# Four gate rows of an mLSTM spread over the partitions by selector matmuls in place of DMAs through DRAM

**Trace summary.** How to read it: one execution, slowest core, us unless ns; L and a number is a source line. 1 busy time by engine, 2 the same in 40 slices (tenths; PEclk the granted TensorE clock), 3 DMA queues, 4 the chain that set the end, 5 groups by cost and what they waited for, 6 DMA issues and landing times.

```text
span 1484.1 us, 29687 instructions
## 1 busy us (share of the span) xinstructions
PE 1390.0 (94%) x11842; PEld 1330.5 (90%) x11842; DVE 840.3 (57%) x1277; ACT 525.0 (35%) x856; POOL 109.5 (7%) x155
## 2 busy tenths in 40 slices
PE   5799999888999999999999899996899999999997
PEld 4799899778999999999998688883899999999997
DVE  5355368555566666632344688887446666664221
ACT  4333535334323232322234456564243232322110
POOL 0122112102000000000100100100010000000000
PEclk9999999779999999999999999997899999999999
DMA  5554474211222222322225687873123222323220
GB/s 197 91 135 103 142 151 115 73 48 57 86 88 96 89 95 85 121 92 97 76 75 194 161 288 205 272 236 108 44 85 100 88 95 85 99 95 125 97 89 22
DMA packets 46940, 170.81 MB, mean 115 GB/s; under 512 B 6206, under 2 KB 7534, under 8 KB 46618
## 3 DMA queue, kind: packets, MB, share of 16 engines
q1 hardware_dynamic: 38506, 143.51, 29.0%
q0 software_dynamic: 8368, 26.38, 8.9%
HBM read 158.35 MB, written 11.51 MB: 114 GB/s over the span
## 4 chain that ended last, share of the span: by engine, by line
PE 86%; DVE 4%; ACT 4%; issue 3%; DMA 2%; POOL 1%; DVEq 0%; ACTq 0%; POOLq 0%
PE ps L520 56%; PE ps L571 14%; PE ps L693 2%; PE ps L922 2%; PE ps L940 1%; PE ps L1029 1%; PE ps L876 1%; ACT w_hi L1098 1%; PE ps L1005 1%; PE ps L925 1%; PE ps L735 1%; PE ps L934 1%; DMA qb<-q_rows 1%; PE ps L709 0%; PE ps L1000 0%
## 5 line engine op out<-in xcount | busy, mean ns | idle before, releaser
L520 PE MATMUL ps<-h_hi,w_hi 128*128 128x260 f32 x1616 | 459.4, 284 | 5.5 <-DVE h_lo L1566 5.0
L1557 DVE TENSOR_TENSOR w_lo<-raw,w_hi 128x1024 fp32r<-128x1024 f32 (+1 forms) x189 | 244.6, 1294 | 386.7 <-ACT w_hi L1098 386.7
L520 PE MATMUL ps<-h_hi,w_lo 128*128 128x260 f32 x1616 | 458.0, 283 | 0.0
L520 PE MATMUL ps<-h_lo,w_hi 128*128 128x260 f32 x1616 | 456.5, 282 | 0.0
L520 PEld LDWEIGHTS ps<-h_hi,w_hi 128*128 128x128 f32 x1616 | 305.5, 189 | 7.3 <-issue 4.4
L520 PEld LDWEIGHTS ps<-h_lo,w_hi 128*128 128x128 f32 x1616 | 305.5, 189 | 0.1
L520 PEld LDWEIGHTS ps<-h_hi,w_lo 128*128 128x128 f32 x1616 | 305.4, 189 | 0.0
L1098 ACT CAST w_hi<-raw 128x1024 fp32r<-128x1024 f32 (+1 forms) x189 | 208.3, 1102 | 227.9 <-PE ps L520 217.4
L520 PE MATMUL ps<-a_lo,w_hi 128*128 128x260 f32 x704 | 199.0, 283 | 0.0
L520 PE MATMUL ps<-a_hi,w_hi 128*128 128x260 f32 x704 | 198.7, 282 | 0.0
L520 PE MATMUL ps<-a_hi,w_lo 128*128 128x260 f32 x704 | 198.7, 282 | 0.0
(11 more groups left out here) (381 smaller groups left out, 2090.0 us busy)
## 6 DMA issues: line engine op xcount, KB each, us to landing
raw<-in_w_ffn SPq DMA_DIRECT2D x88, 512.0 KB, 3.5
raw<-in_w_down SPq DMA_DIRECT2D x32, 704.0 KB, 4.0
k_pages<-in_cache_k SPq DMA_DIRECT2D x32, 512.0 KB, 4.5
v_pages<-in_cache_v SPq DMA_DIRECT2D x32, 512.0 KB, 7.1
raw<-in_w_rec_in SPq DMA_DIRECT2D x29, 512.0 KB, 5.4
raw<-in_w_att_kv SPq DMA_DIRECT2D x24, 512.0 KB, 5.6
raw<-in_w_rec_out SPq DMA_DIRECT2D x8, 512.0 KB, 3.8
raw<-in_w_att_q SPq DMA_DIRECT2D x8, 512.0 KB, 3.5
```

The costliest lines, as they stand in the source:

```text
L520: ins = TE.matmul(half(bank, h), w_part[:, buf, w], m_part[:, k_at + k, h * HALF:(h + 1) * HALF], start=start, stop=stop)
L1557: V.tensor_tensor(w_lo[:, n % 2, 0:nk * P], raw[:, n % RAW, 0:nk * P], w_hi[:, n % 2, 0:nk * P].bitcast(F32), ALU.subtract).then_inc(lo_sp ...
```

**Old kernel.**

- time, median of 3: 1487.21 us (1485.72 to 1490.17)
- the profiled execution: 1485.72 us, span 1484.1 us
- TensorE matmul busy: 1390.0 us, 94% of the span
- VectorE, ScalarE, GpSimd busy: 840.3, 525.0, 109.5 us
- granted TensorE clock, mean: 0.967
- chain that ended last: PE 86%, DVE 4%, ACT 4%, issue 3%, DMA 2%, POOL 1%

**Reference program.**

```python
def rec_mixer(h, w_in, b_mgate, w_gate_up, b_gate, m_norm_g, g_norm_g, w_out, c0, n0, m0, s0):
    ...
    mq, mk, mv, mo, mi, mf, gq, gk, gv, gg, glr = jnp.split(h @ w_in, idx, axis=-1)
    ...
    hm, c, n, m = mlstm_chunkwise(heads(mq, M_HEADS), heads(mk, M_HEADS) * M_HEAD_DIM ** -0.5,
                                  heads(mv, M_HEADS), mi, mf, c0, n0, m0)
    hm = rms_norm(hm, m_norm_g) * jax.nn.sigmoid(heads(mo, M_HEADS).astype(f32))
    ...
    mix = jnp.concatenate([hm.reshape(B, T, M_W), hg.reshape(B, T, GV_W)], axis=-1).astype(h.dtype)
    return mix @ w_out, c, n, m, s
```

**Patch.** Four matmuls per head take the place of the DMAs. A new constant, sel_head (4 x 128 columns of the constants of this layer), has for head h a block of 128 columns whose row h is one and whose other rows are zero. With it as the stationary operand and the four rows as the moving one, each matmul puts row h on all 128 partitions of a PSUM bank: r_intra in bank 0, r_inter in bank 1, r_negm in bank 6, r_s in bank 4. VectorE and ScalarE read them from PSUM. The exponential of r_negm moves ahead of that of e_mat, its tile now shares memory with hn, and the order of some waits on TensorE changes. The stores to and loads from gate_rows and gate_s are gone.

```diff
@@ -78,7 +78,7 @@
           ("conv_s0", FT * 2 * B), ("conv_s1", FT * 2 * B)]
 
 CONSTS = [("ident", P), ("ones", P)]
-CONSTS_REC = [("causal_T", P), ("ones_lo", P), ("ones_hi", P), ("near", (len(NEAR) + 2) * BLK),
+CONSTS_REC = [("causal_T", P), ("ones_lo", P), ("ones_hi", P), ("sel_head", M_HEADS * P), ("near", (len(NEAR) + 2) * BLK),
               ("reset_m", T), ("w_gate_up", G_PAIRS * P)]
 CONSTS_ATT = [("causal", P), ("ones_half", P)]
 
@@ -190,11 +190,9 @@
         k_ws = place("k_ws", [P, B], at=at)
         den_s = place("den_s", [P, B], at=at)
         hnum_s = place("hnum_s", [P, B], at=at)
-        e_negm = place("e_negm", [P, T], at=at)
-        r_all = place("r_all", [P, M_HEADS, 3 * B], at=at)
         assert at[0] <= norm_at, (at[0], norm_at)
         row_q, row_k = v_end[:, :, :, :].rearrange("p c a v -> p (c a) v"), kv[:, :, :]
-        h_head, den = sq[:, 1, :], rstd[:, 0:T]
+        h_head, den, e_negm = sq[:, 1, :], rstd[:, 0:T], hn[:, 0, 0:T]
 
         at = [region]
         lev = place("lev", [P, len(LEVELS) + 2, T], at=at)
@@ -337,13 +335,11 @@
         gtD = Steps(sem("gate_dve"), "f i neg lf b m lfm ms ri a nm r20 r21 r22 r23 s0 s1 s2 mo0")
         gtA = Steps(sem("gate_act"), "exp ln acol")
         gtP = Steps(sem("gate_pe"), "acol")
-        mP = Steps(sem("mlstm_pe"), "scores vtr ktr num0 st0 num1 st1 num2 st2 num3 st3 dens ssq")
-        mA = Steps(sem("mlstm_act"), "ws wi e kt vt en abs abs_s sq lr rms")
+        mP = Steps(sem("mlstm_pe"), "bc0 bc1 bc2 bcs scores vtr ktr num0 st0 num1 st1 num2 st2 num3 st3 dens ssq")
+        mA = Steps(sem("mlstm_act"), "ws wi en e kt vt abs abs_s sq lr rms")
         mD = Steps(sem("mlstm_dve"), "em qw ve p cn0 cn1 cn2 cn3 nend den rden h vw kw nw ns nq kv cs cq hs dn rd hs2 t mix")
         hA, hD = Steps(sem("mlstm_out_act"), "hi"), Steps(sem("mlstm_out_dve"), "lo")
         mG = Steps(sem("mlstm_pool"), "cw")
-        gates_out, s_rows_in = sem("gates_out"), sem("s_rows_in")
-        intra_in, inter_in, negm_in = sem("intra_in"), sem("inter_in"), sem("negm_in")
         rows_out, kb_in, qb_in = sem("rows_out"), sem("kb_in"), sem("qb_in")
         lP = Steps(sem("decay_pe"), "up0 up1")
         lA = Steps(sem("decay_act"), "abs0 exp0 ln0 abs1 exp1 ln1")
@@ -613,6 +609,7 @@
                         ins = TE.transpose(ps[:, hh, c * P:(c + 1) * P], z[:, 20 + 2 * p + hh, c * P:(c + 1) * P], IDENT)
                 ins.then_inc(vP.sem, 1)
 
+            SEL = c_("sel_head").rearrange("p (h m) -> p h m", h=M_HEADS)
             for h in range(M_HEADS):
                 q, k, v = z[:, h, :], z[:, 4 + h, :], z[:, 8 + h, :]
                 first = len(FIRST_SLABS) + PER_HEAD * h
@@ -625,22 +622,28 @@
 
                 if h == 0:
                     pe.wait_ge(drained, len(FIRST_SLABS))
+                    wait(pe, gtD, "mo0")
                     wait(pe, gtA, "acol")
                 else:
-                    wait(pe, mA, "abs", h - 1)
+                    wait(pe, mD, "cq", h - 1)
+                    wait(pe, mA, "rms", h - 1)
+                for bank, row in ((0, r_intra), (1, r_inter), (6, r_negm)):
+                    TE.matmul(ps[:, bank, :], SEL[0:4, h, :], row[:, :], start=True, stop=True).then_inc(mP.sem, 1)
+                TE.matmul(ps[:, 4, 0:3 * B], SEL[0:4, h, :], r_s[:, :], start=True, stop=True).then_inc(mP.sem, 1)
                 for c in range(NC_M):
                     t = slice(c * P, (c + 1) * P)
                     ins = TE.matmul(ps[:, 7, t], k[:, t], q[:, t], start=True, stop=True)
                 ins.then_inc(mP.sem, 1)
                 part(0)
-                if h:
-                    wait(pe, mA, "rms", h - 1)
                 for bank, rows in ((5, v), (4, k)):
+                    if bank == 4:
+                        wait(pe, mA, "ws", h)
                     for c in range(NC_M):
                         ins = TE.transpose(ps[:, bank, c * P:(c + 1) * P], rows[:, c * P:(c + 1) * P], IDENT)
                     ins.then_inc(mP.sem, 1)
                 part(1)
                 wait(pe, mD, "p", h)
+                wait(pe, mA, "en", h)
                 for c in range(NC_M):
                     t = slice(c * P, (c + 1) * P)
                     if c:
@@ -1218,13 +1221,12 @@
 
             for h in range(M_HEADS):
                 first = len(FIRST_SLABS) + PER_HEAD * h
+                wait(act, mP, "bcs", h)
+                S.activation(w_s[:, :, :].rearrange("p a b -> p (a b)"), ps[:, 4, 0:3 * B], ACT.Exp).then_inc(mA.sem, 1)
+                S.activation(w_int[:, :], ps[:, 1, :], ACT.Exp).then_inc(mA.sem, 1)
                 if h:
-                    wait(act, mD, "rd", h - 1)
-                else:
-                    act.wait_ge(s_rows_in, 16)
-                S.activation(w_s[:, :, :].rearrange("p a b -> p (a b)"), r_all[:, h, :], ACT.Exp).then_inc(mA.sem, 1)
-                act.wait_ge(inter_in, 16 * (h + 1))
-                S.activation(w_int[:, :], w_int[:, :], ACT.Exp).then_inc(mA.sem, 1)
+                    wait(act, mD, "mix", h - 1)
+                S.activation(e_negm[:, :], ps[:, 6, :], ACT.Exp).then_inc(mA.sem, 1)
                 wait(act, mD, "em", h)
                 for c in range(NC_M):
                     ins = S.activation(e_mat[:, c, :], e_mat[:, c, :], ACT.Exp, bias=a_col[:, c, h:h + 1])
@@ -1233,8 +1235,6 @@
                 wait(act, mP, "ktr", h)
                 S.copy(k_tok[:, :, :].rearrange("p c k -> p (c k)"), ps[:, 4, :]).then_inc(mA.sem, 1)
                 S.copy(v_tok[:, :, :].rearrange("p c k -> p (c k)"), ps[:, 5, :]).then_inc(mA.sem, 1)
-                act.wait_ge(negm_in, 16 * (h + 1))
-                S.activation(e_negm[:, :], e_negm[:, :], ACT.Exp).then_inc(mA.sem, 1)
 
                 act.wait_ge(drained, first + 1)
                 gate = (z[:, 12:14, :], z[:, 14, :], z[:, 15, :], None)[h]
@@ -1756,8 +1756,9 @@
                     else:
                         split("rec_out", 0, n - S_REC_IN, KT)
 
-                dve.wait_ge(intra_in, 16 * (h + 1))
-                V.tensor_tensor(e_mat[:, :, :], e_mat[:, :, :], cols_(c_("causal_T"), NC_M), ALU.add).then_inc(mD.sem, 1)
+                wait(dve, mP, "bc0", h)
+                V.tensor_tensor(e_mat[:, :, :], ps[:, 0, :].rearrange("p (c t) -> p c t", c=NC_M),
+                                cols_(c_("causal_T"), NC_M), ALU.add).then_inc(mD.sem, 1)
                 wait(dve, mA, "wi", h)
                 V.tensor_tensor(q_w[:, :], q[:, 0:T], w_int[:, :], ALU.mult).then_inc(mD.sem, 1)
                 wait(dve, mA, "vt", h)
@@ -2231,20 +2232,6 @@
             wait(pool, gtD, "mo0")
             pool.dma_start(a["o_m"], m_out[:, :]).then_inc(outs, 16)
             wait(pool, gtA, "acol")
-            for n, row in enumerate((r_intra, r_inter, r_negm)):
-                pool.dma_start(a["gate_rows"][n], row[:, :]).then_inc(gates_out, 16)
-            pool.dma_start(a["gate_s"], r_s[:, :]).then_inc(gates_out, 16)
-            pool.wait_ge(gates_out, 64)
-
-            def gate_row(n, h):
-
-                to, landed_ = ((e_mat[:, :, :].rearrange("p c t -> p (c t)"), intra_in), (w_int[:, :], inter_in),
-                               (e_negm[:, :], negm_in))[n]
-                pool.dma_start(to, a["gate_rows"][n, h:h + 1, :].to_broadcast([P, T])).then_inc(landed_, 16)
-
-            for n in range(3):
-                gate_row(n, 0)
-            pool.dma_start(r_all[:, :, :], a["gate_s"].unsqueeze(0).to_broadcast([P, M_HEADS, 3 * B])).then_inc(s_rows_in, 16)
 
             def sample_rows(h):
 
@@ -2269,14 +2256,9 @@
                 wait(pool, mP, "st3", h)
                 pool.dma_start(row_q, a["rows"][h, 0].unsqueeze(0).to_broadcast([P, B, P])).then_inc(qb_in, 16)
                 if h < M_HEADS - 1:
-                    gate_row(0, h + 1)
                     sample_rows(h + 1)
                 wait(pool, mD, "nend", h)
                 pool.dma_start(a["o_c"][:, h], c_n[:, 0:P]).then_inc(c_out, 16)
-                if h < M_HEADS - 1:
-                    wait(pool, mD, "den", h)
-                    gate_row(1, h + 1)
-                    gate_row(2, h + 1)
                 wait(pool, mD, "cs", h)
                 pool.dma_start(a["o_cs"][:, h], c_s[:, :, :]).then_inc(cs_out, 16)
             pool.dma_start(a["o_n"], n_end[:, :]).then_inc(outs, 16)
@@ -2436,13 +2418,16 @@
     before = (i[:, None] <= i[None, :])
     lo = i < 64
     causal_t = np.where(before, 0, NEG).astype(f)
+    sel = np.zeros((P, M_HEADS, P), f)
+    for h in range(M_HEADS):
+        sel[h, h] = 1
     at_, to_ = i[:, None] % BLK, np.arange(BLK)[None, :]
     near = [(at_ // (2 * m) == to_ // (2 * m)) & (at_ % (2 * m) < m) & (to_ % (2 * m) >= m) for m in NEAR + (1,)]
     near.append(at_ == to_)
     t = np.arange(T)
     cst = {"ident": np.eye(P), "ones": np.ones((P, P))}
     rec = {"causal_T": causal_t, "ones_lo": np.tile(lo, (P, 1)), "ones_hi": np.tile(~lo, (P, 1)),
-           "near": np.concatenate(near, axis=1),
```

(3 more changed lines are left out.)

**After the run.** Change in run time: +0.63%.

The changed kernel takes 1496.32 us (median of 5, 1494.32 to 1499.91) against 1488.94 us before (median of 5, 1485.72 to 1491.34). The ratio is 1.0063, with a 95% interval of 1.0047 to 1.0081: slower by 0.63%, some 9 us. The two medians of five are 7.4 us apart; the ratio rests on more executions, 14 of them of the changed kernel. The execution profiled has a span of 1496.3 us.

The account below looks back on a forecast made before the run. The prediction took TensorE to set the time in the mLSTM heads. Savings of 10.8 us against about 11 us of added matmuls gave +0.2 us on 1487.2; it forecast 1487.2 us, between 1483 and 1491.

Parts of the forecast that it names:

- The wait in head 0 goes: In mLSTM head 0, TensorE's whole wait for the drain of the first slab, 8.7 us, was to go.
- The price of the matmuls: On TensorE in all four mLSTM heads, the added fp32 matmuls and weight loads were to cost about 11 us.
- The slow clock behind the wait goes with it, 1.6 us: In head 0, the slab after the wait ran at clock 0.80, 7.38 us instead of 5.79; this 1.6 us was to go.
- Nothing changes behind the heads: The larger constant and the removed DMA traffic were put at nothing.
- The exponential of r_negm leaves head 2's chain, 0.53 us: In mLSTM head 2, this exponential was to move off the chain of waits, saving 0.53 us.
- The strongest way to slower: Broadcasts cost 1.07 us each and head 0's first drain still waits some 3 us: about 1492 us; chance of slower 0.17.

**Why the prediction was wrong.**

The prediction said 1487.2 us, no change, within 1483 to 1491; the changed kernel took 1496.32 us, 0.63% more than before (1.0047 to 1.0081).

**The main cause of the outcome.** The change puts about 3 us of matmuls per head on TensorE, which bounds the heads. In heads 1 to 3 there is nearly nothing to win for them, so these became 7.6 us longer by the means of two profiles each, as the prediction's terms had it (7.7 us). What should have paid for it, head 0, was by those terms to give back 7.5 us and gave 3.8 us only, because the new matmuls use 4 of the array's 128 rows and TensorE's granted clock fell to 0.50 during and behind them. That is half of the miss of 7.4 us between these profiles and the forecast; the other half is 2.4 us in the GLA stage and 1.4 us behind it, which were put at nothing. With the same matmuls over 128 rows (zeros below the four) the clock stayed at 1.00, head 0 was 8.6 us shorter than before, and the kernel took 1493.15 us beside 1493.20 us for the kernel before: ratio 0.9998 (0.9976 to 1.0021). So without the fall of the clock the outcome is the one that was forecast, though partly by luck: in its one profile heads 1 to 3 are 6.0 us longer than before and the GLA stage 4.9 us, and that span is 4.1 us above the mean of two before. With the selector matmuls in head 0 alone, four rows, the ratio was 0.9956 (0.9934 to 0.9978); in heads 1 to 3 alone, 1.0103 (1.0068 to 1.0139).

**The wait in head 0 goes.** Right. The wait of 8.7 us for the drain of the head's first slab, which hung on the DMAs through DRAM, is absent after the change. It was even worth more: a second profile of the kernel before has 10.3 us. The last broadcast, which the prediction counted as 6.93 us of this wait, had begun 0.7 us ahead of it, so 6.2 us of it lay inside; the sum does not depend on that.

**The price of the matmuls.** Nearly right, 1.4 us low. It was put at 11 us for four heads from 0.89 us per 512 fp32 columns. At full clock the three wide ones take 2.77 us, the small one 0.14 us and the scores behind them 0.2 us more than before, 3.1 us in a head, 12.4 us in four.

**The slow clock behind the wait goes with it, 1.6 us.** This step failed. The old cause was gone, but the kernel got a new one: in head 0 of the changed kernel the three wide matmuls took 4.41 us, the scores 2.00 us and the slab 6.36 us, where the same three pieces over 128 rows took 2.81, 0.98 and 5.74 us. That is 3.2 us in head 0; in head 1, 1.53 and 6.89 us for scores and slab, against 0.98 and 5.75, are 1.7 us more in one of two profiles. The prediction priced the matmuls by columns, at the full clock of the rows that it read, and did not ask what four rows do to the clock. The Trainium skill, page "TensorE: Matmul & The Clock Gate", section "What's actually happening", says that the clock is set by how busy the engine has been, and that the idle state is the slow one. The trace agrees on the two levels, 0.50 and 1.00. But ahead of head 1 TensorE had worked for 12 us without a gap and the clock fell all the same, so being issued back to back did not keep it up here; the kernel with 128 rows shows that the number of rows matters. Why the clock fell in some heads and not in others with the same four-row matmuls stays open.

**Nothing changes behind the heads.** The prediction put the larger constant and the removed DMA traffic at nothing and did not name the longer instruction stream; this step failed as well, by a smaller amount. The GLA stage issues long runs of matmuls of 32 columns, and TensorE stands still in them, up to 4.80 us at a time, with no releaser that the profile shows. Most of the stops have fixed places, 128 matmuls and 128 weight loads apart. The 32 additional matmuls and their 32 weight loads moved these places: the last long stop of the stage's first pass comes after 309 of its matmuls instead of 343, and the kernel before with as many dummy instructions stopped at the same matmuls as the changed one. The Trainium skill, page "Runtime: NRT & Kernel Launch", section "Instruction fetch mechanics", says that an engine's instructions are refilled in blocks of 16 KiB, 256 instructions, by its own DMA queue. The trace agrees on the size: the stops are 256 instructions apart. Within the stop of 4.80 us one packet of 0.02 MB came over the instruction queue:

```profile
q8 instruction: 1, 0.02, 1.7%
```

Another came ahead of the next stop, of 1.69 us, and none within that one. Nor did any come within an earlier stop of 3.02 us, which is not 128 matmuls from the next one and stays unexplained. The same section has the refill mostly hidden; if these stops are refills, in these runs of short matmuls it was not. In four profiles with the longer stream the stage took 124.0 to 127.9 us, in four with shorter ones 119.8 to 123.6 us. The share of this in the measured time stays open: by the mean of two profiles each it is 2.4 us of the loss, and the dummy instructions made the kernel slower by a ratio of 1.0025 (1.0005 to 1.0045), 2.2 us of which were their own work. That the stops are instruction fetches is read from the places, their distance and the queue, and was not tried by itself. The rest of the kernel behind the stage, 1.4 us longer by the means, was not traced to a cause; it took 1112.2 and 1110.4 us in the two profiles of the changed kernel and 1112.2 us in the kernel with head 0 alone, which was faster than before.

**The exponential of r_negm leaves head 2's chain, 0.53 us.** It did leave it, but head 2 was 48.8 and 50.8 us long before and 50.6 and 50.7 us after, too unsteady to show half a us.

**The strongest way to slower** was told as a dearer column price and a wait of 3 us left in head 0, for 1492 us. Neither came: a wide matmul took 0.92 us at full clock, TensorE did not wait for the drain of head 0's first slab, and the clock and the instruction stream were not thought of.

**What to carry to other kernels.**

Work moved from DMA to TensorE has to be priced head by head: where the DMA was hidden it is pure cost, and here doing it in the one exposed place alone turned 0.63% slower into 0.44% faster. A matmul that uses few rows can cost more than its columns, as it can take the clock away from the full matmuls behind it; zero rows up to 128 removed that at no visible price (2.58 instead of 2.77 us for the three wide matmuls). And in a long unrolled stream of short matmuls the places where TensorE stops can move when instructions are added anywhere ahead of it, and its length varied by 2.4 us between two profiles of one kernel, so that a difference of a few us there should not be put down to the data flow.

**What the hardware showed that was not expected.**

- Behind 2.77 us of four-row matmuls the granted clock fell from 1.00 to 0.50 in head 1 of the changed kernel, with 12 us of gapless work ahead of them. During or behind them it fell in head 0, where TensorE had just waited 1.5 us, in each of three profiles with four rows there, and in 3 of 9 of the later heads clearly or in part. With 128 rows it stayed at 1.00 in all four heads, behind the same wait in head 0.
- With four rows the three wide matmuls took 2.77 us and the scores behind them 1.09 us at full clock; with 128 rows 2.58 and 0.98 us.
- TensorE's stops between matmuls of 64 x 32 fell at the same matmul in two profiles of the changed kernel and in two other kernels with as many instructions; their length varied between profiles (4.80, 4.31, 4.67 and 4.47 us). From one such stop to the next it issued 128 matmuls and 128 weight loads, with one packet of 0.02 MB on the instruction queue.
